# Order of score and block-mask matmuls in the selected-block attention of a decoder layer

## The edit

Per part of a unit's scores, the mask matmul now follows the two score matmuls of that part directly; before, the masks of both parts stood behind the score matmuls of both parts.

```diff
-                parts = [(sc[n % 2][:, at:at + w], slice(first * P + key, first * P + key + w))
-                         for at, key, w in score_layout(max(len(tiles[n]), 2))[1]]
-                for out, keys in parts:
+                for at, key, w in score_layout(max(len(tiles[n]), 2))[1]:
+                    keys = slice(first * P + key, first * P + key + w)
+                    out = sc[n % 2][:, at:at + w]
                     nc.tensor.matmul(out, q, kh[br][:, keys], start=True, stop=False)
                     mm = nc.tensor.matmul(out, q, kl[br][:, keys], start=False, stop=not masked)
-                if masked:
-                    rows = slice(32 * (qt - SEL_T), 32 * (qt - SEL_T + 1))
-                    for out, keys in parts:
+                    if masked:
+                        rows = slice(32 * (qt - SEL_T), 32 * (qt - SEL_T + 1))
                         mm = nc.tensor.matmul(out, unselT[rows, c, :], blk[rows, keys], start=False, stop=True)
                 mm.then_inc(scored, 1)
```

## The program it belongs to

```python
_, idx = lax.top_k(score, topn)                  # 8 of 16 blocks per query
...
scs = jnp.einsum('bqgrd,bqgkd->bqgrk', qb, kg).astype(jnp.float32) * scale
scs = scs - slopes[None, None, :, :, None] * dist.astype(jnp.float32)
p = jax.nn.softmax(jnp.where(dist >= 0, scs, NEG), axis=-1)
return jnp.einsum('bqgrk,bqgkd->bqgrd', p.astype(vg.dtype), vg)
```

## Baseline

| | us | share of span |
|---|---|---|
| device time of the profiled execution | 923.98 | |
| its span in the profile | 921.9 | |
| TensorE matmuls busy (PE) | 819.8 | 89% |
| TensorE weight loads busy (PEld) | 701.6 | 76% |
| VectorE busy | 568.3 | 62% |
| ScalarE busy | 432.4 | 47% |
| GpSimd busy | 171.2 | 19% |
| granted TensorE clock, mean | 0.954 of full | |

### One profiled run, no edit

One profiled execution on the slowest core, in us unless ns is written; L12 is line 12 of the kernel. 1 busy time (PEld: TensorE's weight loads), 2 busy tenths in 40 slices (PEclk: granted clock), 3 DMA queues, 4 the chain that ended last, 5 costly groups with the idle time before them and its releaser, 6 DMA issues. The chain is left out here.

```text
span 921.9 us, 19153 instructions
## 1 busy us (share of the span) xinstructions
PE 819.8 (89%) x7748; PEld 701.6 (76%) x7748; DVE 568.3 (62%) x1305; ACT 432.4 (47%) x969; POOL 171.2 (19%) x123
## 2 busy tenths in 40 slices
PE   3899999969797988689889993889999999979997
PEld 3899887757586767578778782789888888868885
DVE  5931111135989888657629983778888788843332
ACT  5621111033565655446524321778778787732221
POOL 0233000030312221010043410122100323032110
PEclk9999999989999999689979996899999999999999
DMA  7230226053313122071144406000001111033431
GB/s 276 97 116 1 80 91 171 12 149 83 98 65 114 47 92 67 15 188 48 47 116 115 127 36 187 2 2 2 3 2 48 48 48 48 3 114 104 131 131 46
DMA packets 31942, 73.04 MB, mean 79 GB/s; under 512 B 5104, under 2 KB 13680, under 8 KB 30832
## 3 DMA queue, kind: packets, MB, share of 16 engines
q1 hardware_dynamic: 31856, 71.83, 25.1%
HBM read 55.57 MB, written 16.25 MB: 78 GB/s over the span
## 5 line engine op out<-in xcount | busy, mean ns | idle before, releaser
L1677 DVE SCALAR_TENSOR_TENSOR n_probsT_low<-n_turned,n_probsT_high 128x512 f16<-128x512 f32 (+3 forms) x192 | 94.5, 520 | 31.4 <-ACT n_probsT_high L1612 29.1
L1602 ACT ACTIVATE n_probs<-n_probs,n_negated_max 128x640 f32<-128x640 f32 (+7 forms) x128 | 94.0, 734 | 25.4 <-DVE n_negated_max L1668 24.6
L657 PE MATMUL n_turned<-identity,n_probs 128*128 128x128 f32 x528 | 82.9, 282 | 16.5 <-ACT n_probs L1602 16.4
L1612 ACT ACTIVATE n_probsT_high<-n_turned 128x512 f16<-128x512 f32 (+3 forms) x192 | 81.1, 457 | 31.0 <-PE n_turned L657 28.6
L657 PEld LDWEIGHTS n_turned<-identity,n_probs 128*128 128x128 f32 x528 | 61.7, 144 | 29.9 <-ACT n_probs L1602 23.3
L1770 PE MATMUL n_scores<-w_and_keys_high,stacks 128*128 128x256 f32 (+2 forms) x192 | 75.3, 392 | 3.8 <-DVE n_negated_max L1668 2.4
L153 POOL TENSOR_TENSOR w_and_keys_low<-w_raw,w_and_keys_high 128x1024 fp32r<-128x1024 f32 x15 | 38.4, 2561 | 155.0 <-ACT w_and_keys_high L146 154.8
L1771 PE MATMUL n_scores<-w_and_keys_low,stacks 128*128 128x256 f32 (+2 forms) x192 | 62.5, 336 | 0.0
L580 PE MATMUL nat<-stacks,xT_high 128*128 128x256 f32 (+1 forms) x192 | 55.0, 287 | 3.0 <-DVE stacks L452 2.6
L1668 DVE CUSTOM_DVE_ANT_0 n_probs<-n_scores,n_bias_full 128x1024 f32<-128x1024 f32 (+3 forms) x64 | 48.3, 754 | 13.0 <-PE n_scores L1775 12.2
L785 ACT ACTIVATE a_probsT_high<-a_turned 128x512 f16<-128x512 f32 (+3 forms) x48 | 21.8, 489 | 72.7 <-PE a_turned L657 72.7
(11 more groups left out here) (266 smaller groups left out, 2524.1 us busy)
## 6 DMA issues: line engine op xcount, KB each, us to landing
w_raw<-in_w_feat SPq DMA_DIRECT2D x23, 512.0 KB, 3.7
features<-staged SPq DMA_DIRECT2D x30, 256.0 KB, 2.0
a_raw<-features SPq DMA_DIRECT2D x36, 128.0 KB, 2.7
s_raw<-features SPq DMA_DIRECT2D x18, 256.0 KB, 4.2
branches_b_c<-in_x SPq DMA_DIRECT2D x8, 512.0 KB, 5.3
silu_gates<-staged SPq DMA_DIRECT2D x16, 256.0 KB, 2.0
gatesT<-silu_gates SPq DMA_DIRECT2D x8, 512.0 KB, 5.3
keys_and_w_out_raw<-in_w_out SPq DMA_DIRECT2D x4, 1024.0 KB, 4.8
```

Source lines behind the costliest of these rows:

```text
L657: mm = nc.tensor.transpose(dst[:, j, :], src[:, c:c + P], ident[:, :])
L1602: nc.scalar.activation(pr[:, n % PS, 0:w], pr[:, n % PS, 0:w], ACT.Exp, scale=-1.0, bias=nmax[:, hb % 4, qt:qt + 1], accum_out=sums[:, hb ...
L1612: nc.scalar.activation(pth[:, g % GS, 0:k, :], tp[g % TS][:, 0:k, :], ACT.Copy, scale=PSCALE).then_inc(t_high, 1)
L1677: nc.vector.scalar_tensor_tensor(out=ptl[:, g % GS, 0:k, :], in0=tp[g % TS][:, 0:k, :], scalar=PSCALE, in1=pth[:, g % GS, 0:k, :], op0=ALU ...
```

## Timing with the edit

Change in run time: +1.1%.

The changed kernel takes 934.23 us (median of 6 runs, 932.86 to 936.39) against 923.58 us for the kernel before in the same comparison: ratio 1.0114, 95% interval 1.0079 to 1.0151. That is 10.65 us or 1.1% slower, 0.23 us above the range that was predicted. The profiled execution took 934.59 us, with a span of 932.5 us (before 921.9).

The account below looks back on a forecast made before the run. TensorE was taken to bound the head-by-head stage. Per unit 0.09, 0.09 and 0.07 make 0.25 us, 8.0 us over 32 units; with 1.0 us back in waits, 924 us became 931 us, range 926.5 to 934.

Parts of the forecast that it names:

- TensorE sets the pace: Head-by-head stage, 587 to 807 us: matmuls waited only 4.4 us for exponentials, so added time moves the end except there.
- the predicted sum: Masked units: 0.25 us added in each of 32 units, 8.0 us in all, before time hidden in waits.
- Entry: Step from a score matmul to a 32-row mask, one more per unit: 0.32 less 0.23, so 0.09 us added.
- Exit: Step from a 32-row mask back to 128-row matmuls, one more per unit: about 0.09 us added.
- A score matmul behind the exit whose successor's load is no longer hidden: Score matmul after the first mask of a unit: takes 0.31 instead of 0.24 us, so 0.07 us added.
- Four units hide theirs in waits for the exponentials: Four masked units: their added time falls into TensorE's waits for ScalarE's exponentials, 1.0 us back.
- The range, 926.5 to 934: Whole kernel, in us, around a forecast of 931 us, 0.8% slower; a little was allowed for pipelining.
- The strongest way to the other side: Mask's late start belongs to the first bf16 load, score loads run under the mask: time stays 924 us; no separate chance.

## Review

### Why the prediction was right in mechanism and too low in time

The change makes the kernel 10.65 us slower in the first comparison and 9.1 us in a repeat. The main cause is that each of 32 units now enters and leaves the 32-row form of matmul twice instead of once, and that TensorE loses time at each switch: 0.33 us into a mask and 0.31 out of it, where a step without a switch takes 0.23. Added up, the 32 units grew by 8.9 us. The runs show that it is the form: with masks that contract over all 128 rows (the flags of four query tiles summed, so the scores differ), the two orders take 916.19 and 914.70 us, and the order is worth 0.6 us in the 32 units instead of 8.9. With both 32-row masks ahead of the scores, one visit per unit, a full unit takes 1.69 us from the last value matmul to the transposes, against 1.66 before the change.

- *TensorE sets the pace, so added steps reach the end.* Right. The masked units grew by 8.9 us in sum and the stage by 8.0; behind a wait for the exponentials, TensorE's clock fell to half in the kernel before and not in the changed one, which gave some 1.1 us back. That the stage grew by just the 8.0 us of the predicted sum is chance.
- *Entry, from the weight load's idle time and the late mask, 0.09 us.* Right in size: 0.33 us to the mask against 0.23 to 0.24 between score matmuls. The evidence was read too strongly, though: the load shows 0.27 us of idle ahead of a 128-row mask too, where the matmuls lose nothing. The Trainium skill's page "TensorEngine Tiling (Array Packing)", section "Key Properties", says that a change of tiling mode drains TensorE; these runs agree as far as they go, at 0.09 us for an entry, but they show the lost time and not the draining.
- *Exit, 0.09 us, with a load that stands still for 0.42 us.* Right: 0.31 to 0.32 us from a mask to the next score matmul, against 0.22 to 0.23 for two masks in a row. The row of that load names the exponentials as what ended the 0.42 us; with the masks first, a score load behind them, which waits for no exponentials, stands still as long, so the form was the right reading.
- *A score matmul behind the exit whose successor's load is no longer hidden, 0.31 less 0.24, 0.07 us.* This is the step that failed. The 0.31 was taken from the unit's first pair, which follows short value matmuls. Behind an exit from a mask the step is 0.34 us, both in the changed kernel and with the masks first, so the term is 0.10 us. In either place the low matmul starts 0.34 us after the load for the high one (711.45 to 711.79 and 712.43 to 712.77 us in the trace of the changed kernel), but in the first pair that load runs 0.03 us ahead of its matmul, and behind an exit it doesn't. With about 0.01 more each on the entries and on the last exit, a unit lost 0.30 to 0.31 us instead of 0.25. Over 32 units this is 9.7 us instead of 8.0. About 0.03 us per unit is left when the masks have 128 rows, so that much is alternation or order and not form.
- *Four units hide theirs in waits for the exponentials, 1.0 us back.* Three did, 0.9 us. The fourth wait, 2.68 us, follows an unmasked unit.
- *The range, 926.5 to 934, and nothing outside the masked units.* The units alone give 923.6 + 8.9 = 932.5 us, which the range holds. Two things that the sum put at nothing took the median 0.23 us past it: a longer stretch at half clock behind the stage added 1.2 us in both traces of the changed kernel, and ahead of the stage the same code scatters (it started at 556.2 and 560.5 us in two traces of the same kernel; 1.4 us of the first pair). The repeat, 931.42 us, lies inside. The prediction gave 0.73 to a change within 1% and 0.25 to over 1% slower; the median came out 1.1% slower, and 1.0% in the repeat.
- *The strongest way to the other side: the late mask is a cost of the first bf16 load, and nothing is added.* It falls: bf16 masks over 128 rows cost no more than 0.01 us extra per step in either order, and a 32-row mask behind bf16 value matmuls still enters 0.09 us late.

### What to carry to other kernels

Where TensorE sets the pace, keep matmuls that use a part of the rows together, and count the visits to the other form; here a visit that ends at short transposes cost 0.18 us (a full unit of 1.63 us with 32-row masks at its end, 1.45 with 128-row masks there), and one in the middle of full-height float32 work 0.28 (1.94 against 1.48 with a mask behind each part, less the 0.18). Take the price of a step from the distance between starts of neighbouring matmuls in the same surroundings, not from the idle time of the weight loads. If the small operand can be padded with zeros to all 128 rows (not tried here with the true flags), the runs say what that could give: a full unit of 1.45 us instead of 1.63, and 914.70 us for the kernel with the masks at the end of the unit, against 921.18.

### What the runs showed of the hardware

A mask matmul over 32 rows is no cheaper than one over 128: the loads take 0.09 and 0.10 us, a mask of 512 columns takes about 0.23 us from start to start in both (0.23 between two of 32 rows, 0.45 from the first of two of 128 to the transposes), and the 32-row form only adds its switches. The Trainium skill's page "TensorE: Matmul & The Clock Gate", section "LDWEIGHTS (loading the stationary operand)", says that a load of 32 rows takes as long as one of 128, as the columns count; the runs agree.

After the same 2.68 us wait of TensorE for the exponentials, the granted clock fell to half (1.2 GHz; a mean of 0.57 of full over 4 us) in both traces of the kernel before and in the two kernels with 128-row masks, and stayed at full in both traces of the changed kernel and with the masks first. For the two kernels that were traced twice, both traces agree; why the clock falls in some and not in others was not tested.
